# Feed-forward up products with the activations stationary, and DMA transposes of their outputs

### What is the reference?

```python
def rms_norm(x, g):
    y = x * lax.rsqrt(jnp.mean(x * x, axis=-1, keepdims=True) + EPS)
    return y * g

def conv_ffn(h, w_gate, w_up, conv_w, conv_b, w_down):
    g = h @ w_gate
    g = causal_depthwise_conv3(g, conv_w) + conv_b      # along the tokens
    return (silu(g) * (h @ w_up)) @ w_down

for i in range(2):
    h = h + (gmlp_chunk_mixer if i == 0 else dilated_attention_mixer)(rms_norm(h, ...))
    h = h + conv_ffn(rms_norm(h, ffn_ln[i]), w_gate[i], w_up[i], conv_w[i], conv_b[i], w_down[i])
return rms_norm(h, final_ln)
```

### What does the change do?

- The up products use `token_unit`: an activation tile is stationary and 512 weight columns move. The weight stream of the up products is reordered to blocks of four feature tiles (two gate, two up), eight units a block, 22 blocks a layer.
- Outputs now have tokens on partitions. ScalarE scales them by a value for each partition while it evacuates them (`f_evac`); VectorE cuts them into two planes of 16 bits (`f_cut_plane`); eight DMA transposes a block, issued by SyncE between the weight loads, turn them (`turn_planes`); VectorE puts the planes together again in `gu` (stage 0). Convolution, SiLU and gate follow as before, one block later.
- The mean of squares of the two feed-forward norms is computed by token only; the product that spreads it over all partitions is dropped.
- `hid` moves by 224 bytes, some buffers are merged, some loops over residual additions are unrolled, and the cuts and transposes of the last down product start some units later.

```diff
+F_UNITS = 4 * KT // UT
+F_BLOCKS = 2 * FB // 4
+F_CUTS = 2 * F_BLOCKS
+F_TURNS = 4 * 16
+LEAD = F_UNITS + AHEAD + RING
+TURNS_AT = {2: (0, 0), 3: (0, 1), 5: (1, 0), 6: (1, 1)}
...
+            def turn_planes(layer, b, p, r):
+
+                sp.wait_ge(f_cut, F_CUTS * layer + 2 * b + r + 1)
+                if b > 0:
+                    sp.wait_ge(gu_set, 4 * b + (4 * F_BLOCKS * layer + 2 * p - 2))
+                for t in range(2):
+                    a = 2 * P * p
+                    sp.dma_start(f_turned[p][r][:, :, P * t:P * (t + 1)],
+                                 turned_planes[r][:, t, a:a + 2 * P].rearrange("p (g f) -> p g f", g=2),
+                                 transpose=True).then_inc(f_landed[layer][p], 16)
+
+            def f_block(layer, u0, b):
+
+                for k in range(F_UNITS):
+                    next_unit(u0 + LEAD + F_UNITS * b + k)
+                    if k in TURNS_AT:
+                        turn_planes(layer, b, *TURNS_AT[k])
...
+            def f_evac(layer, u0, b, i=0):
+
+                act.wait_ge(units_done, 2 * F_UNITS * i + (u0 + F_UNITS * (b + 1)))
+                act.wait_ge(tok_rinv_ready, 2 + 2 * layer)
+                wait_pos(act, f_cut, 4 * i + (F_CUTS * layer + 2 * b))
+                for t in range(2):
+                    nc.scalar.activation(sums[:, t, :], acc[b % 2][:, t, :], ACT.Copy, scale=tok_rinv[:, t:t + 1])\
+                        .then_inc(f_evacuated, 1)
...
+            def f_cut_plane(layer, b, i, r):
+
+                dve.wait_ge(f_evacuated, 4 * i + (F_CUTS * layer + 2 * (b + 1)))
+                if not isinstance(i, int) or b > 0:
+                    for p in range(2):
+                        dve.wait_ge(f_landed[layer][p], 2 * F_TURNS * i + F_TURNS * b)
+                nc.vector.tensor_copy(turned_planes[r], sums_plane(r)).then_inc(f_cut, 1)
...
-                    scale_pair(pair, s, ADDED_F1 if layer else ADDED_F0)
+                    dve.wait_ge(f_landed[layer][p], landed)
+                    for r in range(2):
+                        nc.vector.tensor_copy(gu_plane(r), f_turned[p][r]).then_inc(gu_set, 1)
...
+                for k in range(F_UNITS):
+                    split_step(u0, F_UNITS * (b + 1) + k, rounds=2 * F_UNITS // RING * i)
+                    if not isinstance(i, int) or b > 0:
+                        f_stage(layer, 4 * i + (2 * b - 2 + k // 4), 2 * F_TURNS * i + F_TURNS * b, k % 4, k // 4)
+                    if k in (1, 2):
+                        f_cut_plane(layer, b, i, k - 1)
...
+                for n in range(F_UNITS):
+                    at = u0 + F_UNITS * b + n
+                    token_unit(2 * F_UNITS * i + at, at % RING, acc[b % 2], X, 2 * n, KT,
+                               normed_ready(1 + 2 * layer) if before is not None and b == 0 else None, kind=u0)
...
-            product(U_F0, P_F0, FB, X, KT, normed_ready(1), 1)
+            up_product(0, U_F0, P_F0)
...
-            product(U_F1, P_F1, FB, X, KT, normed_ready(3), 3, deep=True)
+            up_product(1, U_F1, P_F1)
```

More of the change, by code:

```diff
@@ L81 @@
 P_F0 = P_AO + KT // 2
-P_D0 = P_F0 + FB
+P_D0 = P_F0
 P_QKV = P_D0 + KT // 2
@@ L86 @@
 P_F1 = P_WO + KT // 2
-P_D1 = P_F1 + FB
+P_D1 = P_F1
 X_LOADS = KT // 2
@@ L124 @@
 FIRST_KT = UT // 2
-DEEP_STAGES = {7: ((0, 0),), 8: ((0, 1),), 9: ((0, 2), (1, 0)), 10: ((0, 3), (1, 1)), 11: ((1, 2), (1, 3))}
+H_CUT_AT = (9, 4, 4, 4)
+H_TURN_AT = (11, 6, 6, 6)
+H_SET_AT = (20, 18, 18, 18)
+F_UNITS = 4 * KT // UT
[4 more added lines that the diff above has]
+TURNS_AT = {2: (0, 0), 3: (0, 1), 5: (1, 0), 6: (1, 1)}
 LOW_LATER = 3
@@ L216, in trunk @@
         v_rinv = sb("v_rinv", [P, 2])
[L217 to L220, removed]
+        std_rinv = sb("std_rinv", [P, 2, S])
+        std, rinv = std_rinv[:, 0, :], std_rinv[:, 1, :]
+        sums = sb("sums", [P, 2, 2 * S])
+        ssum = sums[:, 0, :]
+        sq = sums[:, 1, :].rearrange("p (a b) -> p a b", a=2)
         mean_w = sb("mean_w", [P, P])
@@ L226, in trunk @@
         conv = sb("conv", [P, S])
-        act_g = sb("act_g", [P, S])
-        hidden = sb("hidden", [P, S])
+        f_turned_a = sb("f_turned_a", [P, 2, 2, S], U16)
         ident = sb("ident", [P, P])
@@ L354, in trunk @@
         gx_ready = sem("gx_ready")
+        f_evacuated = sem("f_evacuated")
+        f_cut = sem("f_cut")
+        f_landed = [[sem(f"f_landed{layer}_{p}") for p in range(2)] for layer in range(2)]
+        gu_set = sem("gu_set")
         tap2 = sem("tap2")
@@ L402, in down_of, with sums_plane, gu_plane @@
             return down_tok[2 if c == BLOCKS - 1 else c % 2]
+        f_turned = [[f_turned_a[:, r, :, :] for r in range(2)],
+                    [std_rinv[:, r, :].bitcast(U16).rearrange("p (g t) -> p g t", g=2) for r in range(2)]]
+        def sums_plane(r):
+            return sums[:, :, :].bitcast(U16).rearrange("p t (f r) -> p r t f", r=2)[:, r, :, :]
+        def gu_plane(r):
+            return gu[:, :, 2:S + 2].bitcast(U16).rearrange("p g (t r) -> p r g t", r=2)[:, r, :, :]
         turned_planes = [hc[:, :, :].rearrange("p a b -> p (a b)").bitcast(U16).rearrange("p (t f) -> p t f", t=2),
@@ L419, in placed, with exact @@
         def placed(tiles, slot, u, a=0, b=UC):
-            at = SKEW // 4 if u < U_U or U_QKV <= u < U_HEADS or U_VLAST <= u < U_WO else 0
+            turned = u < U_U or U_F0 <= u < U_HEADS or U_VLAST <= u < U_WO or u >= U_F1
+            at = SKEW // 4 if turned else 0
             return tiles[slot][:, at + a:at + b]
+        def exact(c, rounds):
+            return c + RING * rounds if isinstance(rounds, int) else c
         def by_chunk(ap):
@@ L468, in _, with next_unit, loads, f_loads @@
             sp.dma_start(vecs[:, :], vecs_d).then_inc(vecs_landed, 16)
[L469 to L473, removed]
+            def next_unit(u):
+                sp.wait_ge(lo_ready, u + 1 - RING)
+                load(u, None, u % RING)
+            def loads(first, last):
+                with sp.Fori(first // RING, last // RING) as q:
+                    for slot in range(RING):
+                        sp.wait_ge(lo_ready, RING * q + (slot + 1 - RING))
+                        load(RING * q + slot, q, slot)
+            def turn_planes(layer, b, p, r):
[12 more added lines that the diff above has]
+                        turn_planes(layer, b, *TURNS_AT[k])
+            def f_loads(layer, u0):
+                for u in range(u0 + LEAD // RING * RING, u0 + LEAD):
+                    next_unit(u)
+                for b in range(F_BLOCKS):
+                    f_block(layer, u0, b)
+                end = u0 + LEAD + F_UNITS * F_BLOCKS
+                for u in range(end, -(-end // RING) * RING):
+                    next_unit(u)
+                return -(-end // RING) * RING
+            loads(OPENING, U_F0 + LEAD // RING * RING)
+            at = f_loads(0, U_F0)
+            loads(at, U_F1 + LEAD // RING * RING)
+            at = f_loads(1, U_F1)
+            loads(at, UNITS)
             def store(t, half):
@@ L499, in norm_sums @@
                 pool.wait_ge(ms_ready, n)
+                if n == 2:
+                    pool.wait_ge(f_cut, F_CUTS)
                 nc.gpsimd.memset(ssum[:, :], 0.0).then_inc(ss_clear, 1)
@@ L555, in split_step @@
                 wait_pos(act, units_done, RING * rounds + (c + 1 - RING))
-                nc.scalar.activation(placed(w_hi, slot, c), raw[slot][:, :], ACT.Copy).then_inc(hi_ready, 1)
+                nc.scalar.activation(placed(w_hi, slot, exact(c, rounds)), raw[slot][:, :], ACT.Copy).then_inc(hi_ready, 1)
             def settled():
@@ L630, in h_turn @@
                 act.wait_ge(planes_cut, 2 * (c + 1))
+                for p in range(2):
+                    act.wait_ge(f_landed[1][p], F_TURNS * F_BLOCKS)
                 wait_pos(act, z_set, 2 * c)
@@ L652, in y_out, with f_stage @@
                     nc.scalar.activation(at, at, ACT.Copy, scale=fin_rinv[:, t:t + 1]).then_inc(y_out_act[t], 1)
-            def ffn_evac(layer, pair, j, stage, s, done):
+            def f_evac(layer, u0, b, i=0):
[5 more added lines that the diff above has]
+                        .then_inc(f_evacuated, 1)
+            def f_stage(layer, j, stage):
                 f = FB * layer + j
                 cv = C_CONV + 4 * FB * layer
-                taken = pair + 1 - (ADDED_F1 if layer else ADDED_F0)
-                if stage == 0:
-                    high_copy(pair, s, done)
                 if stage == 1:
-                    act.wait_ge(pair_taken, taken)
+                    act.wait_ge(gu_set, 2 * (f + 1))
+                    act.wait_ge(hid_ready, f + 1)
                     settled()
@@ L672, in ffn_evac @@
                     settled()
-                    nc.scalar.activation(hid[:, j, 0:S], hidden[:, :], ACT.Copy).then_inc(hid_hi, 1)
-            def ffn(layer, u0, p0, ud, pd):
-                if layer == 0:
[L677 to L698, removed]
@@ new lines, in f_stage, with f_block, token_root @@
```

(133 more changed lines are left out.)

22 lines of the change are left out of this document (9 added, 13 removed).

### Where does the old version spend its time?

How to read it: one execution, slowest core, us unless ns; L and a number is a source line. 1 busy time by engine, 2 the same in 40 slices (tenths; PEclk the granted TensorE clock), 3 DMA queues, 4 the chain that set the end, 5 groups by cost and what they waited for, 6 DMA issues and landing times.

```text
span 2221.7 us, 34527 instructions
## 1 busy us (share of the span) xinstructions
PE 2212.0 (100%) x11928; PEld 1923.1 (87%) x11928; DVE 1460.6 (66%) x1749; ACT 1206.9 (54%) x1526; POOL 59.2 (3%) x56
## 2 busy tenths in 40 slices
PE   9999999999999999999999999999999999999998
PEld 7888888888888888888888989888888888888887
DVE  7486676666666645555468787787666666665554
ACT  6555466666666634444456565556555555544443
POOL 0011100000000000001000000020000000000000
PEclk9999999999999999999999999999999999999999
DMA  8754655555555555556555555456555555566665
GB/s 280 245 180 162 200 198 189 189 189 189 189 189 189 190 190 196 189 190 203 191 190 169 170 166 172 164 186 194 191 188 191 189 189 189 189 211 199 201 202 162
DMA packets 126456, 424.64 MB, mean 191 GB/s; under 512 B 23280, under 2 KB 23408, under 8 KB 125744
## 3 DMA queue, kind: packets, MB, share of 16 engines
q1 hardware_dynamic: 115056, 415.49, 56.8%
q0 software_dynamic: 944, 6.03, 0.7%
q10 hardware_dynamic: 10384, 2.11, 0.5%
HBM read 419.38 MB, written 2.10 MB: 190 GB/s over the span
## 4 chain that ended last, share of the span: by engine, by line
PE 100%; DVE 0%; ACT 0%; ACTq 0%; issue 0%
PE acc L1344 43%; PE acc L1345 23%; PE acc L1367 10%; PE acc L1366 10%; PE acc L1365 10%; PE sc_ps L1367 0%; PE sc_ps L1365 0%; PE sc_ps L1366 0%; PE sc_ps L1558 0%; PE sc_ps L1565 0%; PE acc L1645 0%; PE acc L1503 0%; PE acc L1466 0%; PE acc L1465 0%; PE acc L1464 0%; PE sc_ps L1585 0%
## 5 line engine op out<-in xcount | busy, mean ns | idle before, releaser
L1344 PE MATMUL acc<-X,w_hi 128*128 128x512 f32 x3840 | 1336.7, 391 | 0.0
L914 DVE TENSOR_TENSOR w_lo<-raw,w_hi 128x1024 fp32r<-128x1024 f32 x782 | 962.0, 1234 | 537.6 <-ACT w_hi L556 536.7
L556 ACT ACTIVATE w_hi<-raw 128x1024 fp32r<-128x1024 f32 x782 | 825.7, 1058 | 575.0 <-PE acc L1367 291.0
L1345 PE MATMUL acc<-X,w_lo 128*128 128x256 f32 x3840 | 1082.7, 282 | 0.0
L1344 PEld LDWEIGHTS acc<-X,w_hi 128*128 128x128 f32 x3840 | 720.7, 188 | 150.0
L1345 PEld LDWEIGHTS acc<-X,w_lo 128*128 128x128 f32 x3840 | 725.8, 189 | 0.1
L1365 PE MATMUL acc<-w_hi,hid 128*128 128x512 f32 x688 | 267.9, 389 | 0.0
L1367 PE MATMUL acc<-w_lo,hid 128*128 128x512 f32 x688 | 267.7, 389 | 0.0
L1366 PE MATMUL acc<-w_hi,hid 128*128 128x512 f32 x688 | 267.7, 389 | 0.0
L1365 PEld LDWEIGHTS acc<-w_hi,hid 128*128 128x128 f32 x688 | 129.1, 188 | 26.8
L1366 PEld LDWEIGHTS acc<-w_hi,hid 128*128 128x128 f32 x688 | 129.1, 188 | 26.7
(11 more groups left out here) (198 smaller groups left out, 1380.0 us busy)
## 6 DMA issues: line engine op xcount, KB each, us to landing
raw<-w_stream SPq DMA_DIRECT2D x782, 512.0 KB, 3.4
h<-x_t SPq DMA_DIRECT2D x8, 256.0 KB, 5.8
out<-Z SPq DMA_DIRECT2D x4, 512.0 KB, 3.0
raw<-w_stream SPq DMA_DIRECT2D x4, 256.0 KB, 4.0
WS<-ws_t POOLq DMA_DIRECT2D x1, 1024.0 KB, 7.9
BS<-bs_row POOLq DMA_DIRECT2D x1, 1024.0 KB, 7.3
ln_gain<-ln_row POOLq DMA_DIRECT2D x1, 1024.0 KB, 7.3
ln_bias<-ln_row POOLq DMA_DIRECT2D x1, 1024.0 KB, 7.3
```

Of the source, the lines that this page charges most:

```text
L556: nc.scalar.activation(placed(w_hi, slot, c), raw[slot][:, :], ACT.Copy).then_inc(hi_ready, 1)
L914: nc.vector.tensor_tensor(placed(w_lo, slot, c), raw[slot][:, :], placed(w_hi, slot, c), ALU.subtract)\
L1344: nc.tensor.matmul(bank, hi, moving[:, kt, :], start=first, stop=False)
L1345: op = nc.tensor.matmul(bank[:, S:2 * S], lo, moving[:, kt, 0:S], start=False, stop=last)
```

### What were the times without the change?

| | before |
|---|---|
| time, median of three runs | 2223.59 us (2222.97 to 2224.4) |
| time of the profiled execution | 2223.52 us |
| its span | 2221.7 us |
| TensorE busy | 2212.0 us (100%) |
| VectorE busy | 1460.6 us (66%) |
| ScalarE busy | 1206.9 us (54%) |
| DMA, mean over the span | 191 GB/s |
| granted TensorE clock | 0.999 |

### Did it help?

The kernel now needs 0.84% less time.

| | before | after |
|---|---|---|
| time, median | 2223.48 us | 2204.97 us (2204.57 to 2205.24) |
| ratio after to before | | 0.9916, 95% interval 0.9899 to 0.9933 |
| span of the profiled execution | 2221.7 us | 2203.4 us |
| TensorE matmuls in the trace | 11928 | 10524 |
| TensorE, VectorE, ScalarE busy | 2212.0, 1460.6, 1206.9 us | 2193.8, 1458.0, 1155.3 us |

A forecast was written before the change was run, and what follows sets the result against it. TensorE was taken as the bound: 0.055 us saved in each of 352 units gives 19 us, plus under 1 us for mean-of-squares products, with 1 or 2 us lost at stage borders: 2206 us, 8 in 10 between 2200 and 2270 us.

The forecast's parts named there:

- The kernel is bound by TensorE, and the change acts on its path: Whole kernel: TensorE busy in every slice, the chain of waits all TensorE; the 19 us gain lies on that path.
- The size: Up products: four instructions fewer save 0.055 us a unit, 19 us over 352 units.
- The saving of a unit: Up products: eight pairs of matmuls take 2.775 us, twelve 512-column matmuls 2.720 us, so 0.055 us saved.
- The added transposes are hidden: Up products: transposing 512 KB per block stays off the path if it keeps up; TensorE nearly full, 1 or 2 us lost.
- 19.5 of 21.8 us a block: SyncE's queue in the up products: time eight 64 KB transposes hold it per block, if cost follows the bytes.
- its own row, 2.40 us for 64 KB: Last down product before the change: two 32 KB transposes held their issuing queue 2.40 us a unit, once 3.21 us.
- four buffers and units split two ahead, about 8 us of slack: Up products: four raw buffers and weights split two units ahead give about 8 us of slack for late loads.
- loads that come 5 us late: Up products: transposes in bursts, four steps of about 4.9 us against 2.72 us, may delay a load's issue some 5 us.
- The strongest way to the other side, a queue that needs 24 us a block: Up products: 3.0 us a transpose, 2.2 us a block over TensorE, 97 us over 44 blocks, about 2300 us; slower 0.33.
- The mean of squares, under 1 us: Feed-forward norms: two mean-of-squares products on 256 columns are dropped, saving under 1 us.

### Why was the prediction right, and where it was not?

Predicted were 2206 us; measured 2204.97. Point by point:

**The kernel is bound by TensorE, and the change acts on its path: shown.** TensorE is full in every fortieth of the span but the last, before and after. The two up products shortened by 9.31 and 9.32 us, the launch by 18.5.

**The main cause: 12 matmuls in place of 16 over the same columns in each of the 352 weight units (512 KB, eight 128x128 tiles) of the up products.** A 512-column matmul starts every 0.2267 us and a 256-column one every 0.120 us, so 512 columns in two halves cost 0.0137 us more than in one piece. Four such pieces in 352 units make 19 us. With one matmul of three cut back into two halves of 256 columns, and everything else of the change kept, the kernel took 2227.86 us: 22.9 us more than the changed kernel, the whole gain and 4.4 us over. That the activations are stationary or that the outputs lie by tokens brings nothing of itself; it is what lets every matmul have 512 columns. The price of a cut was forecast a little low (22.9/1408 = 0.0163 us measured). Every matmul in these kernels has its own weight load, so whether the matmul or its load carries the cost is not shown.

**The size: 19 us forecast, 18.6 us measured in the two stages.** The saving of a unit was read as 0.055 us from two rows at each end; over the whole stages it is (488.54 - 479.23)/176 = 0.053 us.

**The added transposes are hidden: shown, but for another reason than given.** Without them the kernel took 2204.36 us, 0.6 us less. Three steps of the reasoning failed.

- The prediction let the cost of issuing follow the bytes and put it at 19.5 of 21.8 us a block (its own row, 2.40 us for 64 KB, gives 19.2). An issue costs 1.23 us at 64 KB as at 32 KB, 9.8 us a block.
- It named the weight loads in that queue but gave their issue no time. The eight of a block take about 4 us. At its own price the queue would have needed more than 23 us a block, over TensorE's 21.8.
- It counted on four buffers and units split two ahead, about 8 us of slack, to cover loads that come 5 us late. The same bytes in sixteen transposes of 32 KB put 19.7 us of transpose issues into a block, close to the forecast price, and the kernel took 2385.17 us, 180 us slower. A block took 25.9 us: about 23.9 of work in the queue, and 2.0 of waiting in a chain that was overlooked. The next block's planes may be cut only when the last transpose of this one has landed, VectorE frees a weight buffer only after that cut, and loads and transposes wait for it in one queue.

The time came out near the forecast by luck in this part: an issue was half as dear as it said, and at the price it said neither the queue nor the slack would have held.

**The strongest way to the other side, a queue that needs 24 us a block:** it did not come at eight issues. It came, and worse (25.9 us a block), at sixteen. Its likelihood was judged from the wrong price, and its 24 us leave out the weight loads as well.

**The mean of squares, under 1 us:** it lies within the 18.6 us and was not taken apart.

The other 0.3 us between the spans is no more than the scatter of the opening: the first up product began at 279.45 us before, at 280.14 us after, and between 279.05 and 279.88 us in the six experiment kernels, whose opening is that of the changed kernel.

### What carries over to other kernels?

When TensorE is full, count matmuls as well as columns: price each length by the distance between starts in the trace, not by the durations shown, and pick the operand to hold stationary so that every matmul is as long as it can be (512 columns here). Price DMA transposes by the issue, and prefer few large ones: 64 KB held the queue no longer than 32 KB, though the large ones kept the DMA engines busier (below). When work is hidden under a full engine, add up everything that its queue issues, the loads that were there before too. Then follow each loop of buffers and waits once around; the queue's own work is only the lower bound.

### What did the runs show of the hardware that was not expected?

**The time of a float32r matmul is not its columns and a fixed piece.** With the granted clock at 1.00 (2.4 GHz, 0.4167 ns a column):

| columns | us apart | beyond the columns | from |
|---|---|---|---|
| 512 | 0.2267 | 0.013 | 5.44/24, all lengths alike |
| 448 | 0.2063 | 0.020 | 1.65/8, all lengths alike |
| 384 | 0.187 | 0.027 | second matmul on 384 columns: up product of 450.96 us / 704 groups, less two of 512 |
| 256 | 0.120 | 0.013 | kernel before: 5.55/16, less one of 512 |
| 128 | 0.111 | 0.058 | second matmul cut in 128 and 384: up product of 529.23 us / 704 groups, less two of 512 and one of 384 |

A group is what one token half and one depth tile take, 704 in each up product: three matmuls, or four where one is cut. The piece beyond the columns is worked out by leaving everything beyond the 512-column matmuls to the short one; the records themselves put part of it on the neighbours. With the second matmul on 384 columns, the start after it comes 0.174 us later, on average from 350 to 700 us (0.014 beyond its columns), and the starts after the two 512-column ones 0.233 us later, where they come 0.2267 us later when all are alike. So between lengths that differ the 512-column matmuls are the dearer ones, but 448 columns cost 0.020 beyond the columns with all lengths alike. 64 columns fewer than 512 saved 0.020 us, 128 fewer 0.040, where 0.027 and 0.053 were due; in the table 256 and 512 columns carry the least. Why is open. The Trainium skill, "TensorE: Matmul & The Clock Gate", section "Back-to-back issue gap", puts the isolated gap of a matmul of N columns at N/2.4 + 2.5 ns, about 216 ns for 512 columns, and the sustained spacing at about 131 ns. The trace agrees with neither: 226.7 ns, sustained, in float32r.

**The DMA share is not a function of the bytes.** In the up products it was 0.76 with eight transposes of 64 KB a block and 0.59 without; with sixteen of 32 KB, the same bytes over a longer block, it was 0.56. Times the length of a block (21.8, 21.8 and 25.86 us) that is 16.6, 12.9 and 14.5 us, so by this estimate the transposes kept the DMA engines busy for 3.7 us a block at 64 KB and 1.6 at 32 KB, on average over the engines. Why the larger ones hold them longer is open.
